# Three projection jobs taken together, tile by tile of h: one change at the seam of two stages

## The chip, the cores and the metric

The kernel runs on the 8 cores of one Trainium2 chip, each core with its own program copy and its own share of the tokens. The time is that of the slowest core, in microseconds (us) on the device. Within a core five engines run their own instruction lists and meet through semaphores: PE (TensorE, matrix products; PEld is its weight load), DVE (VectorE), ACT (ScalarE), POOL (GpSimd) and SP, which here only issues transfers.

## The reference, cut to what matters

The kernel computes one layer of a hybrid decoder. Only its front part is touched: the conditioning vector c gives shift, scale and gate; x is normalised, scaled and shifted to h; and h is multiplied by one wide matrix whose columns are split among the mixers.

```
mod = jax.nn.silu(c) @ ada_w[l] + ada_b[l]
shift, scale, gate = jnp.split(mod[:, None, :], 3, axis=-1)
h = rms_norm(x, norm_pre[l]) * (1.0 + scale) + shift
u = h @ w_in[l]
q, k, v, f_logit, z_rwkv, p_pool, g = jnp.split(u, IN_IDX, axis=-1)
...
qh = rms_norm(heads(q), q_gain) * (HEAD_DIM ** -0.5)
kh = rms_norm(heads(k), k_gain)
...
x = x + gate * rms_norm(y @ w_out[l], norm_post[l])
```

SEQ is 4096, D_MODEL 1024, the wide matrix has 3720 columns.

## The kernel before, in words

The layer is three stages with a barrier between them: `prepare` (weights), `project` (h and u) and `sequence` (the mixers and the output).

`prepare` loads `w_in` in 8 row tiles of 128 through three buffers `wst` and splits each into two fp16 parts, `wh` on ScalarE (L248) and `wl` on VectorE (L325), after VectorE has found the largest value of each row (`row_scale`, L292). At the same time TensorE multiplies the 8 tiles of `ada_w` by silu(c) (L265). SP issues all loads in one order, each held by a semaphore that says its buffer is free. Within the same loops the first block of x is squared (`x_square`, ScalarE), added up (`x_partial`, GpSimd), summed over channels by a matmul with ones (`x_sum`, TensorE, L134), and turned into 1/rms by a root (`x_deviation`, L140) and a reciprocal (`x_inverse`, L146). `gain_factors` makes small scale factors from the q and k gains. When the last adaLN product is there, VectorE adds the bias (L329) and makes the per-channel factors `gcol` and `scol`.

`project` goes over 8 blocks of 512 tokens. For each block VectorE and ScalarE make h in two fp16 parts, `hh` and `hl`, in 8 tiles of 128 channels (`split_h`: `normal` L644 and L652, `h_hi` L566, `h_lo` L658). Then come jobs, each one column group of u: in block 0 four "k" jobs, five "z" jobs and four "v" jobs; odd blocks have q, r, p and g jobs too. A job is 24 matmuls (8 tiles, three part products, L504) into one of two banks `pmm[0]`, `pmm[1]` in turn; v jobs use `pmv` for their second half. ScalarE empties the bank (`evacuate`), VectorE finishes (`finish`), SP stores. Each q or k job is also normalised: squares `sq` and copy `uq` (two halves each) on ScalarE, the mean per head by a matmul into the single bank `pss` (`head_means`, L542), root (`head_std`, L613) and reciprocal (L678) in the single tile `stdb`, the product `qn` (L684) on VectorE, and its split on GpSimd (L774, L776).

Nothing plans at run time: every engine executes the order in which the code is written. The gate row is made at the start of `project`: GpSimd multiplies the identity by each column of `ab` (L756), and TensorE multiplies ones by these diagonals (L546), which spreads the gate over all partitions, ahead of all jobs. Job 0 alone is fed tile by tile: it waits for each piece of h (`early`).

The next block's squares, sum and root start with job 4 (`SQUARE_JOB`) and job 8 (`SUM_JOB`) of each block, and its h pieces with job 9 (`N_JOB`).

Of the kernel before, what the change touches and what calls it, by code (L numbers as in the profile page):

```python
# [148 lines left out]
def prepare(nc, a, m):  # L149

    with ExitStack() as ctx:
# [37 lines left out]
        with nc.Block() as block:  # L189
# [80 lines left out]
            def _(dve):  # L270
# [59 lines left out]

                chain(nc.vector.scalar_tensor_tensor(gcol[:], m.ab[:, KT:2 * KT], 1.0, npre, ALU.add, ALU.mult))
# [14 lines left out]
def project(nc, a, m):  # L346


    with ExitStack() as ctx:
# [104 lines left out]
        with nc.Block() as block:  # L454
# [38 lines left out]
            def _(pe):  # L493
                h, w = (hh, hl), (m.wh, m.wl)

                def products(out, lhs, rhs, early=False):

                    for k in range(KT):
                        if early:

                            pe.wait_ge(hi_done, k + 1)
                            pe.wait_ge(lo_done, k + 1)
# [3 lines left out]
                    return mm  # L506

                def job(n):
# [21 lines left out]
                    else:  # L530
# [3 lines left out]
                                 lambda r, k: h[r][:, side, k, cols], early=(n == 0)).then_inc(mm_done, 1)  # L534
# [9 lines left out]
                pe.wait_ge(gate_set, 1 + KT)  # L544
                for j in range(2):
                    nc.tensor.matmul(pmv[j][:], qn[:, 0:P], stage[2 + j][:], start=True, stop=True).then_inc(gate_mm, 1)  # L546
                for n, (blk, kind, x) in enumerate(jobs):
# [9 lines left out]
                    if j == SUM_JOB and blk + 1 < NB:  # L557
                        x_sum(nc, pe, m, total, px, blk + 1)

            @block.scalar  # L560
            def _(act):
# [9 lines left out]
                def evacuate(n):  # L571
# [3 lines left out]
                    if kind in "qk":  # L575
# [3 lines left out]
                        nc.scalar.activation(sq[:, i % 2, t], pmm[n % 2][:, t], ACT.Square, scale=m.sc[:, 2:3]).then_inc(qk_sq, 1)  # L579
# [3 lines left out]
                    elif kind == "z":  # L583
# [2096 lines left out]
```

## Time and profile before

| | |
|---|---|
| median of the runs | 1548.71 us (3 runs, 1545.89 to 1552.92) |
| the profiled execution, its own time | 1545.33 us |
| its span on the slowest core (core 2) | 1543.5 us (cores: 1530.0 to 1543.5) |
| PE busy | 1381.6 us, 90% of the span |
| DVE, ACT, POOL busy | 64%, 48%, 29% |

The span runs from the first to the last instruction of the slowest core; the own time holds launch work around it. The busy shares are means over three very different stages, so they say little on a change that touches only the first 200 us. Rows below read: start in us, duration in us, engine, line, operation, output <- input, shape, count, and in brackets how long the engine had been idle and what ended that.

### The profile page before, as it was taken

How to read it: one execution, taken by the hardware profiler on the slowest of the kernel's cores; microseconds unless marked ns; L12 is line 12 of the kernel's file. 1: busy time of each engine (PE TensorE's matmuls, PEld its weight loads, DVE VectorE, ACT ScalarE, POOL GpSimd, SP SyncE). 2: the span in 40 equal slices, each digit the busy share in tenths (PEclk: the TensorE clock that was granted, in tenths of full speed). 3: DMA queues.
4: the chain of work that ended last, by engine and by line, in shares of the span. 5: the costliest groups of instructions: out<-in, count | busy, mean ns of one | idle time of the engine just before them, and what ended most of it. 6: DMA issues, size and time to landing. Idle time of an engine off the chain costs nothing. (4 is left out here: it accounts for less than half of the span.)

```text
span 1543.5 us, 29247 instructions; the slowest of 8 cores (1530.0 to 1543.5 us)
## 1 busy us (share of the span) xinstructions
PE 1381.6 (90%) x11499; PEld 1008.4 (65%) x11499; DVE 991.8 (64%) x1783; ACT 739.8 (48%) x1397; POOL 448.6 (29%) x596
## 2 busy tenths in 40 slices
PE   5885989899999999999995359999999996999987
PEld 5882554746565464746473148988888993888853
DVE  3697555535552555535513478989989855999872
ACT  2332323323332333333213757888798543677741
POOL 1011304023121404112103312223313221788932
PEclk9999999999999999999998559999999996999999
DMA  8951151422423162322242222323211145657101
GB/s 270 306 203 55 62 75 67 42 86 62 89 62 90 55 60 91 39 86 63 35 63 59 67 43 63 72 55 80 48 32 41 27 90 111 149 132 190 58 1 55
DMA packets 131285, 128.74 MB, mean 83 GB/s; under 512 B 82726, under 2 KB 109449, under 8 KB 126505
## 3 DMA queue, kind: packets, MB, share of 16 engines
q1 hardware_dynamic: 130925, 126.79, 33.3%
q8 instruction: 91, 1.49, 0.4%
q0 software_dynamic: 224, 0.08, 0.1%
q14 instruction: 45, 0.37, 0.1%
HBM read 90.83 MB, written 36.00 MB: 82 GB/s over the span
## 5 line engine op out<-in xcount | busy, mean ns | idle before, releaser
L504 PE MATMUL pmm<-hh,wh 128*128 128x512 f16 (+3 forms) x832 | 267.0, 334 | 11.3 <-DVE vst L695 6.5
L504 PE MATMUL pmm<-hl,wh 128*128 128x512 f16 (+3 forms) x832 | 266.9, 333 | 0.0
L504 PE MATMUL pmm<-hh,wl 128*128 128x512 f16 (+3 forms) x832 | 266.6, 333 | 0.0
L678 DVE RECIPROCAL stdb<-stdb 128x512 f32<-128x512 f32 (+1 forms) x48 | 122.4, 2550 | 132.5 <-ACT stdb L613 132.5
L774 POOL CAST stage<-qn 128x512 f16<-128x512 f32 (+1 forms) x48 | 24.1, 503 | 504.2 <-DVE qn L684 502.3
L2204 ACT ACTIVATE p<-psc,kfac,sc 128x512 f32<-128x512 f32 x160 | 124.3, 778 | 60.4 <-PE psc L2284 59.5
L2179 POOL TENSOR_TENSOR plo<-p 128x512 f16<-128x512 f32 x116 | 133.7, 1179 | 18.3 <-ACT p L2204 17.9
L504 PEld LDWEIGHTS pmm<-hh,wh 128*128 128x128 f16 x832 | 82.3, 99 | 85.9 <-issue 9.8
L504 PEld LDWEIGHTS pmm<-hl,wh 128*128 128x128 f16 x832 | 82.2, 99 | 76.1 <-issue 12.7
L504 PEld LDWEIGHTS pmm<-hh,wl 128*128 128x128 f16 x832 | 82.2, 99 | 69.1 <-issue 1.9
L2383 DVE TENSOR_REDUCE kfac<-pm 128x1 f32<-128x512 f32 x160 | 104.1, 682 | 8.8 <-PE pm L2257 7.7
L265 PE MATMUL pcol<-ccol,adaw 128*128 128x1 f32 x384 | 82.8, 352 | 25.7 <-DMA adaw<-in_ada_w 25.7
L504 PE MATMUL pmm<-wh,hh 128*128 128x256 f16 (+1 forms) x320 | 95.5, 298 | 9.1 <-ACT stage L596 9.1
L265 PEld LDWEIGHTS pcol<-ccol,adaw 128*128 128x128 f32 x384 | 82.6, 332 | 27.4 <-DMA adaw<-in_ada_w 18.1
L579 ACT ACTIVATE sq<-pmm,sc 128x512 f32<-128x512 f32 (+1 forms) x48 | 27.9, 581 | 144.5 <-PE pmm L504 144.5
L504 PE MATMUL pmm<-wh,hl 128*128 128x256 f16 (+1 forms) x320 | 95.4, 298 | 0.0
L504 PE MATMUL pmm<-wl,hh 128*128 128x256 f16 (+1 forms) x320 | 95.4, 298 | 0.0
L2283 PE MATMUL psc<-qa,ka 128*128 128x128 f16 x640 | 91.4, 220 | 0.5 <-DVE qb L2393 0.5
L2284 PE MATMUL psc<-qb,kb 128*128 128x128 f16 x640 | 91.5, 221 | 0.0
L585 ACT ACTIVATE stage<-pmm,mix 128x512 f32<-128x512 f32 x40 | 27.5, 688 | 130.8 <-PE pmm L504 118.8
L706 DVE SCALAR_TENSOR_TENSOR stage<-carry,mix,stage 128x1 f32<-128x1 f32 x40 | 17.6, 441 | 106.2 <-ACT stage L585 105.8
L2300 PE MATMUL po<-v,p 128*128 128x129 f16 x640 | 76.9, 221 | 6.7 <-DVE plo L2405 4.9
(378 smaller groups left out, 3485.1 us busy)
## 6 DMA issues: line engine op xcount, KB each, us to landing
xt<-in_x SPq DMA_DIRECT2D x32, 512.0 KB, 7.1
wst<-in_w_in SPq DMA_DIRECT2D x8, 1860.0 KB, 18.3
adaw<-in_ada_w SPq DMA_DIRECT2D x8, 1536.0 KB, 15.6
scratch_z<-stage SPq DMA_DIRECT2D x40, 256.0 KB, 2.5
scratch_v<-vst SPq DMA_DIRECT2D x32, 260.0 KB, 8.4
v<-scratch_v SPq DMA_DIRECT2D x8, 1040.0 KB
scratch_k<-stage SPq DMA_DIRECT2D x32, 256.0 KB, 2.6
zf<-scratch_z SPq DMA_DIRECT2D x16, 256.0 KB, 2.7
```

The source lines that it names most:

```text
L265: mm = nc.tensor.matmul(pcol[:, j:j + 1], adaw[:, k % 2, j * P:(j + 1) * P], ccol[:, k:k + 1], start=(k == 0 and j == 0), stop=(k == KT - ...
L504: mm = nc.tensor.matmul(out, lhs(l, k), rhs(r, k), start=(k == 0 and c == 0), stop=(k == KT - 1 and c == 2))
L579: nc.scalar.activation(sq[:, i % 2, t], pmm[n % 2][:, t], ACT.Square, scale=m.sc[:, 2:3]).then_inc(qk_sq, 1)
L585: nc.scalar.activation(stage[s][:], pmm[n % 2][:], ACT.Copy, scale=mix[:, 1, x:x + 1]).then_inc(z_own, 1)
L678: nc.vector.reciprocal(stdb[:, t], stdb[:, t]).then_inc(qk_rec, 1)
L774: nc.gpsimd.tensor_copy(stage16[s][:, 0, t], qn[:, t]).then_inc(qk_hi, 1)
L2179: tt(plo[:, k % NP, :], p32[:, k % NP, :], hi, ALU.subtract).then_inc(lo_p, 1)
L2204: nc.scalar.activation(p32[:, k % NP, :], psc[k % 2][:], ACT.Exp, bias=xb[:, head % SLOTS, t, b:b + 1], scale=m.sc[:, 0:1]).then_inc(exp_d, 1)
L2283: nc.tensor.matmul(out[:, js], ka[slot][:, ks], qa[slot][:, qs], start=not diag, stop=False, skip_group_check=True)
L2284: g = nc.tensor.matmul(out[:, js], kb[slot][:, ks], qb[slot][:, qs], start=False, stop=True, skip_group_check=True)
L2300: nc.tensor.matmul(o[:, oc:oc + VW], hi[:, js], v[head % SLOTS][:, b * CB + j, 0:VW], start=(t % 2 == 0 and b == 0 and j == 0), stop=False ...
L2383: nc.vector.tensor_reduce(mx[:, head % SLOTS, t, q:q + 1], pm[n % NM][:], AX.X, ALU.max).then_inc(pm_d, 1)
```

## The change

It has four parts. The first three jobs of block 0 are taken together: for each tile k of h, TensorE does the three part products of jobs 0, 1 and 2, into `pmm[0]`, `pmm[1]` and `pmv[0]`. The gate row is made behind them, in banks `pmv[1]` and `px`, from diagonals that now lie in the part of `hl` that block 1 uses later, multiplied by `m.ones` (1/1024), for which VectorE multiplies the gate columns by 1024 first; VectorE copies the gate out and makes the tables of the pooling ahead of finishing job 4, and GpSimd fills `vst` instead of VectorE. In `prepare` the gain factors go from before the reduction of weight tile 6 to before that of tile 4, ScalarE's squares stand all behind the fifth `wh`, and root and reciprocal of x go one weight tile ahead. ScalarE's waits for `mix_d`, `v_ones` and `tab_set` go from ahead of all jobs to the jobs that use them.

```diff
@@ prepare, ScalarE
                 for k in range(KT):
-                    if k == KT - 1:
+                    if k == KT - 2:
                         x_deviation(nc, act, m, total, psum, 0)
...
-                    if k >= X_TILE - 1:
-                        for j in range(4 * (k - X_TILE + 1), min(KT, 4 * (k - X_TILE + 2))):
+                    if k == X_TILE - 1:
+                        for j in range(KT):
                             x_square(nc, act, m, total, squares, 0, j)
@@ prepare, VectorE
                 for k in range(KT):
-                    if k == KT - 3:
+                    if k == KT - 5:
                         gain_factors()
+                    if k == KT - 2:
+                        x_inverse(nc, dve, m, total, 0)
                     if k + 1 < KT:
                         row_scale(k + 1)
-                    if k == KT - 2:
-
-                        x_inverse(nc, dve, m, total, 0)
...
+                nc.vector.tensor_scalar(m.ab[:, 2 * KT:3 * KT], m.ab[:, 2 * KT:3 * KT], float(DM), None, ALU.mult)
@@ project
+        gate_rows = hl[:, 1, :, :].rearrange("p k t -> p (k t)").bitcast(F32)[:, 0:DM]
...
+        HEAD_START = 3
+        gate_banks = (pmv[1], px)
+
+        def bank_of(n):
+            return pmv[0] if n == HEAD_START - 1 else pmm[n % 2]
@@ project, TensorE
+                def first_jobs():
+
+                    for k in range(KT):
+                        pe.wait_ge(hi_done, k + 1)
+                        pe.wait_ge(lo_done, k + 1)
+                        for n in range(HEAD_START):
+                            c0 = FOX_W + jobs[n][2] * P
+                            mm = products(bank_of(n)[:], lambda l, k: w[l][:, k, c0:c0 + P], lambda r, k: h[r][:, 0, k, :], (k,))
+                            if k == KT - 1:
+                                mm.then_inc(mm_done, 1)
...
-                pe.wait_ge(gate_set, 1 + KT)
+                first_jobs()
+                pe.wait_ge(gate_set, KT)
                 for j in range(2):
-                    nc.tensor.matmul(pmv[j][:], qn[:, 0:P], stage[2 + j][:], start=True, stop=True).then_inc(gate_mm, 1)
+                    nc.tensor.matmul(gate_banks[j][:], m.ones[:], gate_rows[:, j * 512:(j + 1) * 512], start=True, stop=True).then_inc(gate_mm, 1)
...
-                    job(n)
+                    if n >= HEAD_START:
+                        job(n)
@@ project, ScalarE
-                        nc.scalar.activation(uq[:, i % 2, t], pmm[n % 2][:, t], ACT.Copy, scale=m.sc[:, 2:3]).then_inc(qk_u, 1)
+                        nc.scalar.activation(uq[:, i % 2, t], bank_of(n)[:, t], ACT.Copy, scale=m.sc[:, 2:3]).then_inc(qk_u, 1)
...
-                act.wait_ge(mix_d, 2)
-                act.wait_ge(v_ones, 1)
-                act.wait_ge(tab_set, 5)
@@ project, VectorE
                 for n, (blk, kind, x) in enumerate(jobs):
                     j = n - first[blk]
+                    if n == HEAD_START + 1:
+                        gate_and_tables()
                     finish(n)
@@ project, GpSimd
-                nc.gpsimd.memset(qn[:, 0:P], 1.0).then_inc(gate_set, 1)
+                nc.gpsimd.memset(vst[:], 1.0).then_inc(v_ones, 1)
                 for j in range(KT):
-                    nc.gpsimd.tensor_tensor(stage[2 + j // 4][:, (j % 4) * P:(j % 4 + 1) * P], m.ident[:],
+                    nc.gpsimd.tensor_tensor(gate_rows[:, j * P:(j + 1) * P], m.ident[:],
                                             m.ab[:, 2 * KT + j:2 * KT + j + 1].to_broadcast([P, P]), ALU.mult).then_inc(gate_set, 1)
```

TensorE at the start of `project`, before: the gate matmuls stand first, then job 0 through all its tiles in one bank. Rows give line, operation, output <- inputs and width.

```order
L546 MATMUL pmv<-stage,qn 128x512 x2
L504 MATMUL pmm<-hh,wh 128x512
L504 MATMUL pmm<-hl,wh 128x512
L504 MATMUL pmm<-hh,wl 128x512
L504 MATMUL pmm<-hh,wh 128x512
```

TensorE at the same place in the changed kernel, first tile of h and the start of the second (its job matmuls are at L507 there), with what each row waits for:

```order
L507 MATMUL pmm<-hh,wh 128x512 [waits prepare_p_row_clear,prepare_p_w_in2]
L507 MATMUL pmm<-hl,wh 128x512
L507 MATMUL pmm<-hh,wl 128x512
L507 MATMUL pmm<-hh,wh 128x512
L507 MATMUL pmm<-hl,wh 128x512
L507 MATMUL pmm<-hh,wl 128x512
L507 MATMUL pmv<-hh,wh 128x512
L507 MATMUL pmv<-hl,wh 128x512
L507 MATMUL pmv<-hh,wl 128x512
L507 MATMUL pmm<-hh,wh 128x512 [waits prepare_p_row_clear,prepare_p_w_in2]
```

The two waits are those for the two parts of the tile (the semaphores are reused from `prepare` and carry its names). Behind the eighth tile come the gate matmuls, two normalisation matmuls in a row, and job 3:

```order
L561 MATMUL pmv<-hl,ones_over_channels 128x512 [waits prepare_p_ada_in0]
L561 MATMUL px<-hl,ones_over_channels 128x512
L556 MATMUL pss<-sq,headmean 128x512 [waits prepare_p_silu]
L556 MATMUL pss<-sq,headmean 128x512 [waits prepare_p_w_max,prepare_p_silu]
L507 MATMUL pmm<-hh,wh 128x512 [waits prepare_p_allmax]
```

GpSimd at the start of `project`, before (ISA is a reconfiguration of the engine):

```order
L754 MEMSET qn 128x128
L756 ISA
L756 TENSOR_TENSOR stage<-ident,ab 128x128 x8
L758 IOTA it 128x16
L774 CAST stage<-qn 128x512 [waits prepare_p_w_lo]
```

and in the changed kernel, where the one reconfiguration, the iota and the wide fill stand ahead of the diagonals:

```order
L774 ISA
L774 IOTA it 128x16
L776 MEMSET vst 128x2080
L778 TENSOR_TENSOR hl<-ident,ab 128x128 x8
L794 CAST stage<-qn 128x512 [waits prepare_p_w_lo]
```

VectorE in the changed kernel, from the third normalisation on: gate copies and tables now stand ahead of the first z job (L724 to L727), where before they stood ahead of all jobs.

```order
L702 SCALAR_TENSOR_TENSOR qn<-uq,qkgain,stdb 128x512
L738 COPY gate<-pmv 128x512
L738 COPY gate<-px 128x512
L740 TENSOR_SCALAR past_start<-valid 128x1
L742 TENSOR_SCALAR it<-it,past_start 128x16
...
L751 RECIPROCAL rtab<-rtab 128x32
L724 SCALAR_TENSOR_TENSOR stage<-carry,mix,stage 128x1
L726 COPY carry<-pmm 128x1
L727 SCALAR_TENSOR_TENSOR stage<-pmm,mix,stage 128x511
L696 RECIPROCAL stdb<-stdb 128x512
```

In total TensorE, GpSimd and SP execute the same number of operations as before; VectorE has the one multiplication more and the fill less.

## Rows read from the trace of the kernel before

**Rows 1.** Waits of TensorE, 115 to 760 us: waiter, releaser, total, times, longest

```profile
PE pmv L546 <- POOL stage L756: 17.8, 1, 17.8
PE pmm L504 <- DVE hl L658: 4.6, 1, 4.6
```

**Rows 2.** Timeline of the weight stage, VectorE and TensorE

```profile
60.02 4.03 DVE L292 TENSOR_REDUCE rowmax<-wst 128x1 f32<-128x3720 f32 x1 [2.64 <-DMA wst<-in_w_in]
...
92.31 2.05 PE L134 MATMUL psum<-gate,ones_over_channels 128*128 128x512 f32 x2
...
94.16 20.48 PE L265 MATMUL pcol<-ccol,adaw 128*128 128x1 f32 x96
...
114.68 0.18 DVE L329 TENSOR_TENSOR ab<-pcol,cols 128x24 f32<-128x24 f32 x1 [1.41 <-PE pcol L265]
```

**Rows 3.** Timeline of GpSimd at the start of the projection

```profile
125.96 6.44 POOL L756 TENSOR_TENSOR stage<-ident,ab 128x128 f32<-128x128 f32 x8 [7.06 <-issue]
```

**Rows 4.** Timeline of VectorE: gate copies, fill of vst, last table operation

```profile
137.21 1.28 DVE L724 COPY gate<-pmv 128x512 f32<-128x512 f32 x2
138.87 1.79 DVE L725 MEMSET vst<- 128x2080 f16 x1 [0.38 <-issue]
...
142.01 0.35 DVE L739 RECIPROCAL rtab<-rtab 128x32 f32<-128x32 f32 x1
```

**Rows 5.** Groups of GpSimd: a fill, count, total us, mean ns

```profile
L1196 POOL MEMSET X<- 128x1024 f32 x16 | 15.2, 950 | 19.1 <-PE bank L1589 18.9
```

**Rows 6.** Timeline of VectorE: low pieces of h tiles 0, 4, and 6 with 7

```profile
122.08 0.68 DVE L658 TENSOR_TENSOR hl<-h,hh 128x512 f16<-128x512 f32 x1
...
131.26 0.88 DVE L658 TENSOR_TENSOR hl<-h,hh 128x512 f16<-128x512 f32 x1
...
135.82 1.47 DVE L658 TENSOR_TENSOR hl<-h,hh 128x512 f16<-128x512 f32 x2
```

**Rows 7.** Timeline of TensorE at its start in the projection

```profile
132.45 3.78 PE L546 MATMUL pmv<-stage,qn 128*128 128x512 f32 x4 [17.81 <-POOL stage L756]
...
136.03 0.63 PE L504 MATMUL pmm<-hh,wh 128*128 128x512 f16 x1
...
136.45 0.63 PE L504 MATMUL pmm<-hl,wh 128*128 128x512 f16 x1
...
138.54 0.38 PE L504 MATMUL pmm<-hl,wh 128*128 128x512 f16 x1
...
138.76 0.38 PE L504 MATMUL pmm<-hh,wl 128*128 128x512 f16 x1
```

**Rows 8.** The same of core 5

```profile
127.75 3.68 PE L546 MATMUL pmv<-stage,qn 128*128 128x512 f32 x4 [17.83 <-POOL stage L756]
131.26 0.38 PE L504 MATMUL pmm<-hh,wh 128*128 128x512 f16 x1
```

**Rows 9.** Timeline of one normalisation: matmul, ScalarE, VectorE

```profile
153.43 1.02 PE L542 MATMUL pss<-sq,headmean 128*128 128x512 f32 x2
154.29 0.38 PE L504 MATMUL pmm<-hh,wh 128*128 128x512 f16 x1
...
154.79 0.69 ACT L613 ACTIVATE stdb<-pss,eps 128x512 f32<-128x512 f32 x1
...
155.51 3.35 DVE L678 RECIPROCAL stdb<-stdb 128x512 f32<-128x512 f32 x1 [1.79 <-ACT stdb L613]
158.90 0.75 DVE L684 SCALAR_TENSOR_TENSOR qn<-uq,qkgain,stdb 128x512 f32<-128x512 f32 x1
```

**Rows 10.** Timeline later in block 0: VectorE, ScalarE, TensorE

```profile
171.64 0.75 DVE L684 SCALAR_TENSOR_TENSOR qn<-uq,qkgain,stdb 128x512 f32<-128x512 f32 x1
...
173.07 0.73 DVE L709 SCALAR_TENSOR_TENSOR stage<-pmm,mix,stage 128x511 f32<-128x511 f32 x1
...
177.41 0.69 ACT L585 ACTIVATE stage<-pmm,mix 128x512 f32<-128x512 f32 x1 [1.17 <-DMA scratch_z<-stage]
...
187.09 1.02 PE L134 MATMUL px<-inv_rms,ones_over_channels 128*128 128x512 f32 x2
```

More of the change, by code:

```diff
@@ L494, in _, with products @@
                 h, w = (hh, hl), (m.wh, m.wl)
[L496 to L502, printed above, removed]
+                def products(out, lhs, rhs, tiles=range(KT)):
+                    for k in tiles:
                         for c, (l, r) in enumerate(((0, 0), (0, 1), (1, 0))):
@@ L533, in job @@
                         products(pmm[n % 2][:, 0:cols.stop - cols.start], lambda l, k: w[l][:, k, c0:c0 + P],
-                                 lambda r, k: h[r][:, side, k, cols], early=(n == 0)).then_inc(mm_done, 1)
+                                 lambda r, k: h[r][:, side, k, cols]).then_inc(mm_done, 1)
                 def head_means(i):
@@ L557, in _ @@
                     if j == SUM_JOB and blk + 1 < NB:
+                        if blk == 0:
+                            pe.wait_ge(gate_out, 2)
                         x_sum(nc, pe, m, total, px, blk + 1)
@@ L589, in evacuate @@
                     elif kind == "p":
-                        if i:
-                            act.wait_ge(p_free, i)
+                        act.wait_ge(*((p_free, i) if i else (tab_set, 5)))
                         nc.scalar.activation(pb[:], pmm[n % 2][:, 0:E], ACT.Copy, scale=m.sc[:, 2:3])
@@ L597, in evacuate @@
                     elif kind == "v":
+                        if i == 0:
+                            act.wait_ge(v_ones, 1)
                         wait_free(act, n)
@@ L715, in finish, with gate_and_tables @@
                             .then_inc(ready[s], 1)
+                def gate_and_tables():
+                    dve.wait_ge(gate_mm, 2)
+                    for j in range(2):
+                        nc.vector.tensor_copy(m.gate[:, j * 512:(j + 1) * 512], gate_banks[j][:]).then_inc(gate_out, 1)
+                    dve.wait_ge(tab_made, 1)
+                    nc.vector.tensor_scalar(past_start[:], m.valid[:, STRIDE - 2:STRIDE - 1], float(HALO), None, ALU.mult).then_inc(tab_set, 1)
+                    dve.wait_ge(tab_set, 1)
+                    nc.vector.tensor_scalar(it16[:], it16[:], past_start[:, 0:1], None, ALU.add).then_inc(tab_set, 1)
+                    dve.wait_ge(tab_set, 2)
+                    for g, wn in enumerate(WINDOWS):
+                        hs, k = slice((g % 2) * 64, (g % 2) * 64 + 64), g // 2
+                        nc.vector.tensor_scalar(pweight[hs, k:k + 1], m.sc[hs, 2:3], -float(wn), None, ALU.mult)
+                        g_set = nc.vector.tensor_scalar(rtab[hs, k, :], it16[hs, :], float(wn), 1.0 / wn, ALU.min, ALU.mult)
+                        if g % 2:
+                            g_set.then_inc(tab_set, 1)
+                    dve.wait_ge(tab_set, 4)
+                    nc.vector.reciprocal(rtab[:], rtab[:]).then_inc(tab_set, 1)
                 nc.vector.memset(carry[:], 0.0).then_inc(carry0, 1)
@@ L721, in _ @@
                 split_h(0, range(KT))
-                dve.wait_ge(gate_mm, 2)
-                for j in range(2):
-                    nc.vector.tensor_copy(m.gate[:, j * 512:(j + 1) * 512], pmv[j][:]).then_inc(gate_out, 1)
-                nc.vector.memset(vst[:], 1.0).then_inc(v_ones, 1)
-                dve.wait_ge(tab_made, 1)
-                nc.vector.tensor_scalar(past_start[:], m.valid[:, STRIDE - 2:STRIDE - 1], float(HALO), None, ALU.mult).then_inc(tab_set, 1)
-                dve.wait_ge(tab_set, 1)
-                nc.vector.tensor_scalar(it16[:], it16[:], past_start[:, 0:1], None, ALU.add).then_inc(tab_set, 1)
-                dve.wait_ge(tab_set, 2)
-                for g, wn in enumerate(WINDOWS):
-                    hs, k = slice((g % 2) * 64, (g % 2) * 64 + 64), g // 2
-                    nc.vector.tensor_scalar(pweight[hs, k:k + 1], m.sc[hs, 2:3], -float(wn), None, ALU.mult)
-                    g_set = nc.vector.tensor_scalar(rtab[hs, k, :], it16[hs, :], float(wn), 1.0 / wn, ALU.min, ALU.mult)
-                    if g % 2:
-                        g_set.then_inc(tab_set, 1)
-                dve.wait_ge(tab_set, 4)
-                nc.vector.reciprocal(rtab[:], rtab[:]).then_inc(tab_set, 1)
                 dve.wait_ge(fb_in, 16)
@@ L753, in _ @@
             def _(pool):
-                nc.gpsimd.memset(qn[:, 0:P], 1.0).then_inc(gate_set, 1)
-                for j in range(KT):
-                    nc.gpsimd.tensor_tensor(stage[2 + j // 4][:, (j % 4) * P:(j % 4 + 1) * P], m.ident[:],
-                                            m.ab[:, 2 * KT + j:2 * KT + j + 1].to_broadcast([P, P]), ALU.mult).then_inc(gate_set, 1)
                 nc.gpsimd.iota(it16[:], pattern=[[1, HALO]], base=1, channel_multiplier=0,
                                allow_small_or_imprecise_dtypes=True).then_inc(tab_made, 1)
+                nc.gpsimd.memset(vst[:], 1.0).then_inc(v_ones, 1)
+                for j in range(KT):
+                    nc.gpsimd.tensor_tensor(gate_rows[:, j * P:(j + 1) * P], m.ident[:],
+                                            m.ab[:, 2 * KT + j:2 * KT + j + 1].to_broadcast([P, P]), ALU.mult).then_inc(gate_set, 1)
                 steps = [0]
```

4 lines of the change are left out of this document (3 added, 1 removed).

## The prediction

> **What bounds the kernel now.** I read the waits of TensorE first, then the timeline of the first 215 us engine by engine, because the diff touches only the weight stage and the first block of the projection. The waits [rows 1] say that TensorE, once the projection runs, hardly idles: between 115 and 760 us there are two stalls that matter. It waits 17.8 us for GpSimd, which makes the diagonals of the gate row, before its first matmul, and 4.6 us for the last pieces of h at the edge from block 0 to block 1. So a projection job is worth its TensorE time, and the place to look is the 17.8 us.
>
> The timeline of the weight stage [rows 2] shows what ends it: VectorE reaches the sum of `pcol` and `cols` at 114.68 after 1.41 us of idle time released by TensorE, whose last 96 adaLN matmuls run from 94.16 to 114.64. They follow the matmul over the squares of x (92.31), which stands right behind the fifth adaLN round; it does not wait for GpSimd there. The stage ends when TensorE's adaLN rounds end, not when VectorE does.
>
> **The weight stage, part by part.** Moving the gain factors, the squares of x, their root and the reciprocal ahead changes nothing on TensorE's chain, so I price it at 0. The cover: the gain factors (six tiny instructions) go to where VectorE idles 2.64 us for a weight tile [rows 2]; the root now stands ahead of the seventh `wh`, and so waits until the matmul of 92.31 is through (94.4); its reciprocal, the last reduction and the last three `wl` pieces follow at 95.2, and with the same durations they end near 111, still before 114.64. If all of it came 3.7 us later the cover would be gone; a gain is excluded, since TensorE's rounds keep their place and their DMA slots (the waits that free weight and adaLN tiles are on pieces that do not move). The added multiplication of 8 columns by 1024 stands on the path behind 114.68: between 0.05 us (pipelined) and 0.2 us (like its neighbour, 0.18); I take 0.1.
>
> **GpSimd at the start of the projection.** Its eight diagonal products run from 125.96 to 132.40, behind 7.06 us of "issue" time [rows 3]. Now an iota (0.15) and the fill of `vst` (2080 fp16 columns) come first. VectorE's fill of that size takes 1.79 [rows 4]; GpSimd's fill of 1024 columns takes 0.95 [rows 5], so 1.9 here. The 7.06 us belong to a reconfiguration ahead of the first real operation, and the instruction order shows one of them before and one after, so: 118.9 + 7.1 + 0.15 + 1.9 + 6.4 = 134.5. Bounds: 127.4 if the gap vanishes, 141.6 if it comes twice.
>
> **The first three jobs.** The pieces of tile 0 are complete at 122.76, of tile 4 at 132.14, of tile 7 at 137.29 [rows 6]: 2.3 us a tile at first, 1.7 at the end. TensorE can therefore begin at 122.9 instead of 132.45. It has 3 jobs x 24 = 72 matmuls of 512 columns. Their spacing is 0.427 us at first and 0.216 later [rows 7], that is 1.2 and 2.4 GHz. On the slowest core the first matmul stood at 132.45 and the spacing halved near 137.9, after 5.4 us; core 5 went from 127.75 to 131.26 and was at the short spacing by then, at most 3.5 us [rows 8]. With 5.4 us: 12.7 matmuls until 128.3, the other 59.3 x 0.216 = 12.8, end E = 141.1. With 3.5 us: E = 140.2. In neither does it catch up with the tiles (tile 7 would be reached at 139.2, it is there at 137.3), so VectorE's pace costs nothing. E = 141.0. Before, job 2 ended at 153.43 [rows 9]. The gain at this point is 12.4 us.
>
> **What is given back.** I follow the queues from E to the matmul over the squares of block 1, which stood at 187.09 [rows 10] and from which on both kernels have the same order and state.
> - The gate matmuls now stand behind E: 2 float32 matmuls of 512 columns. The one on the normalisation sums takes 0.86 at the fast clock (153.43 to 154.29, [rows 9]), so 1.7. GpSimd is done at 134.5, so no wait.
> - Normalisation matmul 0, formerly between jobs 1 and 2, now comes after E: 0.86.
> - Normalisation matmul 1 needs the root of number 0, as `pss` is one bank. From matmul to root 1.06, from root to the release of its reader 0.82; less the 0.86 that the matmul itself takes, a stall of 1.0.
> - Then job 3 (5.2 us) runs from E + 4.5. Three banks are full at once and are emptied through one chain: root 0.6 to 0.8, reciprocal 3.39, product 0.75 [rows 9], for each k job one after the other. `uq` has two halves, so ScalarE empties bank `pmv` only after product 0 (E + 7.9), bank of job 3 after product 1 (E + 13.4). Job 4 runs E + 10.5 to 15.7, job 5 E + 16.6 to 21.7: both find their bank free, with about 2 us to spare.
> - VectorE ends product 2 at E + 18.9, then copies the gate (1.28) and makes the tables: from the end of the fill (140.66) to 142.36 is 1.7 [rows 4]. So it reaches the first z job at E + 22.0, which takes 1.0 (0.73 for the long piece [rows 10], the rest for two one-column ones). Job 6 needs that stage tile: ready E + 23.0, TensorE free at E + 21.7, stall 1.3.
> - Product 3 ends at E + 27.0 and the second z job is finished at 28.4; job 7 needs it, stall 0.3. Store of the first z: it landed at 177.41, 5.0 us after product 3 ended at 172.39 [rows 10]; now E + 32.1, so ScalarE empties job 6 late and job 8 stalls 0.1.
> - GpSimd's seven additions for block 1 start after split 3 and end at E + 38.8; TensorE reaches its matmul at E + 39.0. That is 0.2 us of margin.
> Sum: 1.7 + 0.86 + 1.0 + 1.3 + 0.3 + 0.1 = 5.3. Gain at the end of block 0: 12.4 - 5.3 = 7.1, less 0.1 for the multiplication: 7.0 us. Behind it nothing differs: the 4.6 us before block 1 hang on this matmul and move with it. The profiled execution took 1545.33 us with a span of 1543.5 and would become 1538.3; the median shown, 1548.71, lies 3.4 above it. I forecast 1548.7 - 7.0 = 1541.7.
>
> **Rivals.**
> (a) The chain behind the three jobs is looser than I have it: the wake-ups overlap, the tables take less, TensorE reaches 2.4 GHz early. If none of the stalls (2.7 us) came and E were 140.2, the gain is 10.4: 1538.3. For it: my stalls of 1.0 to 1.3 are differences of long sums. Against: the two-half `uq` and the single `stdb` are certain, and 4.1 us a job is what they measure.
> (b) Something behind the chain is later still: GpSimd's additions (margin 0.2) or a second 7 us gap (gate matmuls then wait 0.6), and VectorE's split slowed by GpSimd (its subtraction goes from 0.68 to 0.88, [rows 6]). One or two of these cost 1 to 4 us: gain 3 to 6, about 1544.
> (c) The other side: TensorE stays at 1.2 GHz through the first jobs because it changes bank after every third matmul. Then the 72 matmuls take 30.7 us, E = 153.6, 12.6 later than forecast, the gain of 7.0 turns into a loss of 5.6: 1554.3. It decides from the moment the spacing halves: at 142.2 instead of 128.3 the change is worth nothing. For it: nothing in this trace has three banks in rotation. Against: between jobs the bank changes as well and the spacing of 0.216 holds. The Trainium skill, "TensorE: Matmul & The Clock Gate", section "A second HAM failure mode: psum-queue depth-cycling", says that a kernel cycling through banks idled for moments often enough that its clock swung between the two levels; by that rule this rival is the likely one. No run here shows it yet, and the rows give a third matmul in the same bank no gap at all, so I leave it a small chance.
> (d) The change does nothing, since the weight stage sets the start and a wait moves elsewhere: 1548.7. Against: 122.9 against 132.45 is read directly.
>
> **How the numbers follow.** 0.5% of 1548.7 is 7.7 us, about what a measurement of this kernel can tell from no change, and my 7.0 lies just under it. Chances: forecast (gain 6 to 8) 0.50, (a) 0.24, (b) 0.17, (c) 0.06, (d) 0.03. Of the forecast's case about a third lands above 7.7, by its own spread and by that of the medians (the runs shown span 7 us), so faster by over 0.5%: 0.24 + 0.17 = 0.41, of (b) none. Slower by over 0.5% needs (c) to last through a fourth job (another 5.2): 0.04 with the spread. The rest, 0.55, lies within. The forecast's own range is 1538.5 to 1545; leaving out (c) and the far end of (a) gives 1536.5 to 1547.
>
> **What would show it.** First matmul of the projection near 122.9 and 9.5 us ahead of before; its spacing halves within 6 us; last of the 72 near 141; GpSimd's products end near 134.5 with one gap of 7; the wait on the first root 1 us, on the first z stage 1.3 us; the matmul over the squares of block 1 near 180.0 against 187.09; the sum in the weight stage at 114.7 as before, with more idle time ahead of it. I am wrong if the spacing of 0.427 goes past 130, if that last matmul waits for GpSimd by more than 1 us, or if the 4.6 us at the edge of block 1 grow.

## The result, and the profile after

The changed kernel takes 1541.9 us in the median of 13 runs (1537.2 to 1545.1), the kernel before 1549.5 in ten runs beside it (1543.4 to 1552.9): a ratio of 0.9954 with a 95% interval of 0.9937 to 0.9972, that is 7.1 us less (4.3 to 9.8). Some executions of any of these kernels, as three more of before at 1670.8 to 1682.1, fall in a slower state of the chip at a lower clock, and all times in this document leave them out. 1541.7 was forecast, 7.0 less. The profiled execution took 1543.58 us. From its profile, first the span and then the engines:

```profile
span 1541.5 us, 29248 instructions; the slowest of 8 cores (1526.4 to 1541.5 us)
...
PE 1385.6 (90%) x11499; PEld 1011.9 (66%) x11499; DVE 987.8 (64%) x1783; ACT 739.8 (48%) x1397; POOL 450.2 (29%) x596
```

The waits of TensorE from 115 to 760 us, which answer to [rows 1]:

```profile
PE pmm L507 <- ACT hh L584: 8.3, 1, 8.3
PE pmm L507 <- ACT stage L615: 6.6, 3, 2.8
PE pmm L507 <- DVE vst L713: 5.8, 3, 4.5
PE pmm L507 <- DVE hl L676: 4.6, 1, 4.6
PE pmm L507 <- DVE stage L727: 2.9, 2, 2.0
PE pss L556 <- ACT stdb L634: 1.3, 3, 0.9
```

The 17.8 us for GpSimd have become 8.3 us for the first piece of h. The 4.6 us at the edge of block 1 are as before. New are a wait of 0.9 us for `stdb` behind the three jobs and those for two z stage tiles (2.9 us). The rows for `stage` L615 and `vst` are not new: before they read 6.3 and 5.8 us.

VectorE at the end of the weight stage, beside [rows 2]:

```profile
96.82 3.35 DVE L146 RECIPROCAL gate<-gate 128x512 f32<-128x512 f32 x1
...
115.11 0.18 DVE L328 TENSOR_TENSOR ab<-pcol,cols 128x24 f32<-128x24 f32 x1 [2.67 <-PE pcol L265]
115.32 0.17 DVE L330 TENSOR_SCALAR ab<-ab 128x8 f32<-128x8 f32 x1
115.40 0.16 DVE L331 SCALAR_TENSOR_TENSOR gcol<-ab,cols 128x8 f32<-128x8 f32 x1
```

VectorE idles 2.67 us instead of 1.41 ahead of the sum of `pcol` and `cols`, and the sum is no earlier. The added multiplication costs 0.08, the distance to the next row. The reciprocal of x stands at 96.82, 1.6 later than forecast, so that some of the cover is gone, but not all.

TensorE through the first three jobs, beside [rows 7]:

```profile
123.42 0.59 PE L507 MATMUL pmm<-hh,wh 128*128 128x512 f16 x1 [8.35 <-ACT hh L584]
...
127.21 0.59 PE L507 MATMUL pmm<-hh,wh 128*128 128x512 f16 x1
127.63 0.38 PE L507 MATMUL pmm<-hl,wh 128*128 128x512 f16 x1
127.85 0.38 PE L507 MATMUL pmm<-hh,wl 128*128 128x512 f16 x1
...
141.05 1.02 PE L561 MATMUL pmv<-hl,ones_over_channels 128*128 128x512 f32 x2
...
142.77 1.02 PE L556 MATMUL pss<-sq,headmean 128*128 128x512 f32 x2
144.66 1.10 PE L556 MATMUL pss<-sq,headmean 128*128 128x512 f32 x2 [0.87 <-ACT stdb L634]
145.59 0.38 PE L507 MATMUL pmm<-hh,wh 128*128 128x512 f16 x1
```

The starts lie 0.42 apart until 127.63 and 0.22 apart from there on: by this spacing, 1.2 and then 2.4 GHz, the clock rises 4.2 us after the first matmul, and stays up through some 60 matmuls in three banks. (The granted clock that the profile gives reads 1.00 in the slow part too, from 123 to 128 us, so the low level at the start is read from the spacing alone; so it is before and in the job-by-job order below.) GpSimd, beside [rows 3]:

```profile
126.14 0.14 POOL L774 IOTA it<- 128x16 f32 x1 [9.07 <-issue]
126.24 1.82 POOL L776 MEMSET vst<- 128x2080 f16 x1
128.04 6.26 POOL L778 TENSOR_TENSOR hl<-ident,ab 128x128 f32<-128x128 f32 x8
```

The products end at 134.3, long before TensorE asks for them at 141.05. Then the later part of block 0, which answers to [rows 10]; the SPq row groups four z stores, of which the first is issued at 170.23:

```profile
163.90 0.39 PE L507 MATMUL pmm<-hh,wh 128*128 128x512 f16 x1 [0.89 <-DVE stage L727]
...
167.14 0.75 DVE L702 SCALAR_TENSOR_TENSOR qn<-uq,qkgain,stdb 128x512 f32<-128x512 f32 x1
...
170.23 8.16 SPq L487 DMA_DIRECT2D scratch_z<-stage  x4
...
174.75 0.69 ACT L605 ACTIVATE stage<-pmm,mix 128x512 f32<-128x512 f32 x1 [3.01 <-DMA scratch_z<-stage]
...
176.47 0.39 PE L507 MATMUL pmm<-hh,wh 128*128 128x512 f16 x1 [2.04 <-DVE stage L727]
...
181.66 1.06 PE L134 MATMUL px<-inv_rms,ones_over_channels 128*128 128x512 f32 x2
```

TensorE waits 0.89 us ahead of job 6, not at all ahead of job 7, and 2.04 us ahead of job 8. The last is the step that differs from the forecast of 0.1: the first z store is issued at 170.23 and ScalarE may use its tile again only at 174.75, 4.5 us later; before it was 2.7 us (174.73, and 177.41 in [rows 10]).

**The measure of the experiments.** The spans of cores and runs differ by more than most terms here. So I time, on each core, from the sum of `pcol` and `cols` (VectorE) to the reciprocal that ends the norm of block 1 (L146 on `inv_rms`, right behind the matmul over the squares), and take the mean of 8 cores. I call it the stretch; the expectations call it M or the time from the sum. It begins at the end of the weight stage and so says nothing on `prepare`. Before it is 73.6 us (73.0 to 74.5), after 68.8 (67.9 to 70.0): 4.8 less. What follows agrees: from that reciprocal to that of block 7 523.9 and 525.4 us, from there to the end 829.6 and 828.0, within the scatter of cores.

### The profile page after: what moved, and what is told of

It is laid out like the page before. It is cut to its first block and busy times, and to the rows that moved or that the text cites. A ratio compares the mean times of both kernels' runs of the same rounds, so it can differ in the third digit from the quotient of the medians.

```text
span 1541.5 us, 29248 instructions; the slowest of 8 cores (1526.4 to 1541.5 us)
## 1 busy us (share of the span) xinstructions
PE 1385.6 (90%) x11499; PEld 1011.9 (66%) x11499; DVE 987.8 (64%) x1783; ACT 739.8 (48%) x1397; POOL 450.2 (29%) x596
## 5 line engine op out<-in xcount | busy, mean ns | idle before, releaser
L507 PE MATMUL pmm<-hh,wh 128*128 128x512 f16 (+3 forms) x824 | 264.9, 334 | 24.1 <-ACT hh L584 8.3
L507 PE MATMUL pmm<-hl,wh 128*128 128x512 f16 (+3 forms) x824 | 264.6, 333 | 0.0
L507 PE MATMUL pmm<-hh,wl 128*128 128x512 f16 (+3 forms) x824 | 264.5, 333 | 0.0
L507 PEld LDWEIGHTS pmm<-hh,wh 128*128 128x128 f16 x824 | 81.8, 99 | 97.9 <-ACT hh L584 13.6
L507 PEld LDWEIGHTS pmm<-hl,wh 128*128 128x128 f16 x824 | 81.7, 99 | 73.8 <-issue 11.6
L507 PEld LDWEIGHTS pmm<-hh,wl 128*128 128x128 f16 x824 | 81.8, 99 | 68.1 <-issue 1.9
L265 PE MATMUL pcol<-ccol,adaw 128*128 128x1 f32 x384 | 82.9, 352 | 26.3 <-DMA adaw<-in_ada_w 26.2
L507 PE MATMUL pmm<-wh,hh 128*128 128x256 f16 (+1 forms) x320 | 95.6, 299 | 9.4 <-ACT stage L615 9.4
L265 PEld LDWEIGHTS pcol<-ccol,adaw 128*128 128x128 f32 x384 | 82.6, 332 | 28.0 <-DMA adaw<-in_ada_w 17.4
L507 PE MATMUL pmm<-wl,hh 128*128 128x256 f16 (+1 forms) x320 | 95.4, 298 | 0.0
L507 PE MATMUL pmm<-wh,hl 128*128 128x256 f16 (+1 forms) x320 | 95.1, 297 | 0.0
L724 DVE SCALAR_TENSOR_TENSOR stage<-carry,mix,stage 128x1 f32<-128x1 f32 x40 | 16.1, 403 | 105.1 <-ACT stage L605 104.7
```

The costliest lines, as they stand in the source:

```text
L265: mm = nc.tensor.matmul(pcol[:, j:j + 1], adaw[:, k % 2, j * P:(j + 1) * P], ccol[:, k:k + 1], start=(k == 0 and j == 0), stop=(k == KT - ...
L507: mm = nc.tensor.matmul(out, lhs(l, k), rhs(r, k), start=(k == 0 and c == 0), stop=(k == KT - 1 and c == 2))
```

## Experiments

**Undoing the part in `prepare`.** Everything else of the change stays.

```diff
-                    if k == KT - 2:
+                    if k == KT - 1:
                         x_deviation(nc, act, m, total, psum, 0)
...
-                    if k == KT - 5:
+                    if k == KT - 3:
                         gain_factors()
```

> The changed kernel with only the weight stage put back (gain factors, squares, root and reciprocal of x at their old places; the multiplication by 1024 stays). M is the time from the sum of pcol and cols in the weight stage to the reciprocal of 1/rms of block 1, mean over the 8 cores: 73.6 us before, 68.8 in the changed kernel. Theory (TensorE's adaLN rounds end the weight stage): M stays at 68.8 within 0.5 and the sum still waits for TensorE, only with 1.4 us of idle time ahead of it in place of 3.0. Rival (the moves are worth something): VectorE becomes the last to arrive, and the idle time ahead of the sum vanishes on some core.

One execution took 1539.25 us; the stretch is 68.6, as it should be, and VectorE still idles 0.6 to 2.3 us ahead of the sum on every core, where it idles 2.1 to 3.6 in the changed kernel. The part in `prepare` is worth nothing: TensorE ends the stage in both, and the sum stands at 112.5 us in the mean of the cores here, at 112.9 in the changed kernel and at 112.2 before.

**Gate copies and tables later.** VectorE makes them ahead of finishing job 6, not job 4.

```diff
-                    if n == HEAD_START + 1:
+                    if n == 6:
                         gate_and_tables()
```

> The changed kernel with gate copies and tables moved from ahead of finishing job 4 to ahead of finishing job 6, where VectorE waits anyway. Theory (what is given back is VectorE's chain: tables delay the first z job and product 3, and product 3 the store that holds ScalarE): the stalls before job 6 (0.9 us) and job 8 (2.0 us on the slowest core) both go, M falls from 68.8 to about 66.0, and the whole kernel gains 2.8 us on the changed one. Rival (the late landing of the first z store has its own cause, two stores side by side): only the stall before job 6 goes, the one before job 8 stays near 2 us, M about 67.9.

1538.1 us, a ratio to before of 0.9942 (0.9921 to 0.9962). The stretch is 65.2 on all cores (standard deviation 0.09), 3.6 less than after. Waits of TensorE on core 2, 110 to 200 us:

```profile
PE pmm L507 <- ACT hh L584: 8.3, 1, 8.3
PE pss L556 <- ACT stdb L634: 0.9, 1, 0.9
PE pmm L507 <- DVE hl L676: 0.3, 1, 0.3
```

Both waits for z stage tiles are gone, so those 2.9 us hang on VectorE's extra work in that place. The stretch came out 0.8 below what I expected; the section on the store says what became of the stall ahead of job 8.

**Matrix order of the first three jobs.** The head start alone, job by job: job 0 fed tile by tile, jobs 1 and 2 behind it.

```diff
-                    for k in range(KT):
-                        pe.wait_ge(hi_done, k + 1)
-                        pe.wait_ge(lo_done, k + 1)
-                        for n in range(HEAD_START):
+                    for n in range(HEAD_START):
+                        for k in range(KT):
+                            if n == 0:
+                                pe.wait_ge(hi_done, k + 1)
+                                pe.wait_ge(lo_done, k + 1)
```

> The changed kernel, but the first three jobs run one after the other (job 0 waits for each tile of h, jobs 1 and 2 follow), all else the same. Theory (the gain is that TensorE works on three jobs while VectorE makes the tiles): job 0 ends near 138.5, jobs 1 and 2 take 5.2 us each, the three end near 149 in place of 141 on the slowest core, M = 68.8 + 8 = 77, slower than before by 3 us, and by more if the thin stream of job 0 (three matmuls per tile) keeps TensorE at 1.2 GHz: up to 82. Rival (the gain comes from no longer waiting for GpSimd's diagonals, not from taking the jobs together): M stays below 71.

1553.7 us, a ratio to before of 1.0051 (1.0026 to 1.0075), and a stretch of 78.3: slower than before. TensorE on core 2:

```profile
130.56 0.59 PE L507 MATMUL pmm<-hh,wh 128*128 128x512 f16 x1 [0.98 <-DVE hl L677]
130.94 0.63 PE L507 MATMUL pmm<-hl,wh 128*128 128x512 f16 x1
131.37 0.63 PE L507 MATMUL pmm<-hh,wl 128*128 128x512 f16 x1
132.98 0.59 PE L507 MATMUL pmm<-hh,wh 128*128 128x512 f16 x1 [0.97 <-DVE hl L677]
...
138.09 0.55 PE L507 MATMUL pmm<-hl,wh 128*128 128x512 f16 x1
138.48 0.38 PE L507 MATMUL pmm<-hh,wl 128*128 128x512 f16 x1
```

With three matmuls for each tile, one tile in 2.2 to 2.4 us, the spacing stays at 0.43 until 138.1, 16.7 us after the first matmul at 121.40, against 4.2 us in the changed kernel; over the cores it is 16 to 20 against 2.5 to 5.9. To put three jobs on each tile is therefore the part that pays, 9.5 us of the stretch, both by filling the waits and by bringing the short spacing early. How much each of the two gives was not separated.

**A warm clock.** Eight matmuls of 512 columns ahead of the first jobs, while TensorE waits for h. Their result is thrown away.

```diff
+                for _ in range(8):
+                    nc.tensor.matmul(pss[:], m.wh[:, 0, 0:P], m.wh[:, 0, 0:BT], start=True, stop=True)
                 first_jobs()
```

> The changed kernel with 8 matmuls of 512 fp16 columns added on TensorE ahead of the first jobs, into the bank of the normalisation sums, which nobody reads. They fill the 3.7 us in which TensorE waits for the first tile. Theory (in the first three jobs TensorE is behind VectorE only because of its low clock at the start): the spacing of 0.427 us ends some 4 us earlier, the three jobs then end one tile (1.9 us) behind the last piece of h: 1.2 us earlier than in the changed kernel on the slowest core, M from 68.8 to 67.8. Rival (TensorE idles between tiles now and falls back to the low spacing): the 0.427 spacing comes back behind the third tile, M 68.8 or more.

The profiled execution took 1534.2 us; the stretch is 67.1. On core 2:

```profile
118.72 3.41 PE L559 MATMUL pss<-wh 128*128 128x512 f16 x8 [4.17 <-PEq L82]
122.89 0.38 PE L507 MATMUL pmm<-hh,wh 128*128 128x512 f16 x1 [0.76 <-ACT hh L586]
123.10 0.38 PE L507 MATMUL pmm<-hl,wh 128*128 128x512 f16 x1
```

The spacing is short from the first matmul of the jobs on; TensorE now catches up with the tiles and waits 0.3 us for each of three. But the wait for `stdb` behind the three jobs comes 29.5 to 29.6 us behind the sum, where it comes at 29.5 to 30.4 in the changed kernel: the slow start costs that one 0.1 to 0.2 us in the mean, since VectorE's tiles hold the kernel with the short spacing back. Of the 1.8 us won, 1.2 are in the stall ahead of job 8, which was 0.3 to 1.3 (mean 0.7, against 1.95), as the store took 2.8 to 3.8 us. The short spacing doesn't explain that, and the gain that I expected came for another reason than mine.

**Two jobs instead of three**, with the tables late.

```diff
-        HEAD_START = 3
+        HEAD_START = 2
```

> As the kernel with late tables (M = 65.2), but only two jobs are taken together. Theory: 48 matmuls do not fill VectorE's pace, TensorE ends them 1.3 us behind the last piece of h, 2 us earlier than three jobs, but has the third job (5.2 us) still to do: M = 65.2 + 3.2 = 68.4, less up to 0.9 since only two banks are full at once. Rival (with two of three matmul slots used TensorE falls back to 1.2 GHz between tiles): M above 70.

The profiled execution took 1554.0 us, in a later batch of runs in which the kernel before took 1564.8. That batch is slower behind block 1, where the reciprocals of blocks 1 and 7 lie 534 to 537 us apart instead of 521 to 525, while the first matmul still comes 8.3 us behind the sum, so I compare stretches across batches. The stretch is 67.9 against 65.2 with three: the third job is worth 2.7 us. With two, TensorE waits 0.7 to 1.0 us for most of the later tiles, but the spacing halves within 5.5 us on all cores and stays short.

**Tables behind the first z job.**

```diff
+                    finish(n)
                     if n == HEAD_START + 1:
                         gate_and_tables()
-                    finish(n)
```

> The changed kernel with gate copies and tables one step later: behind finishing job 4 but still ahead of normalising the fourth job. Theory (the stall before job 8 comes from product 3 being late, the one before job 6 from the first z job being late): the stall before job 6 (0.9) goes, product 3 stays where it was, the stall before job 8 grows to about 2.8, M stays at 68.8 within 0.6. Rival (the late landing of the first z store comes from the first z job being finished late): both stalls go, M near 66.

1558.8 us in that same batch; the stretch is 67.6, between the two theories, and so for neither. The stall ahead of job 6 fell from 0.89 to 0.24 as expected, but that ahead of job 8 didn't grow to 2.8: it was 1.4 to 1.9. TensorE was there earlier by the 0.65, yet VectorE's product 3 was 0.4 earlier too (51.7 us behind the sum on core 5, against 52.1), and the store took 3.6 to 4.1 us instead of 4.0 to 4.8. A store that takes another time in each kernel for the same 256 KB was what remained to be explained.

**What makes the store slow.** I first took it for the three stores (one k, two z) that stand in the queue together. But before has the same three together: both answers hold 0.79 MB. Transfers of core 2 in the changed kernel, 169.5 to 175 us, in 40 slices (busy share of the 16 DMA engines in tenths, then GB/s), and queue q8, which carries program code:

```profile
DMA  0000000018999998999999983000000000000000
GB/s 0 0 0 0 0 0 0 0 52 313 335 320 454 335 395 328 343 387 343 358 387 357 387 305 112 15 15 30 22 22 30 30 15 30 30 15 30 30 15 0
...
q8 instruction: 1, 0.02, 1.5%
...
scratch_z<-stage SPq DMA_DIRECT2D x2, 256.0 KB, 4.5
```

Fifteen engines' worth is through after some 2.2 us at 350 GB/s; then a tail of 2 us runs at 15 to 30 GB/s, one engine's rate (350 / 16 is 22). In front of the tail, in time, lies one packet of program code, 16 KB. The records do not say on which of the 16 engines a packet went, so that the code and the late share went over the same one is my reading of the tail and not shown. By the records of the packets on all 8 cores, this fetch begins 0.55 to 1.03 us behind the issue of the first z store and takes 1.3 to 1.9 us, and the store takes 4.0 to 4.8. Before, it begins 3.6 to 4.3 us behind the issue; the store takes 2.6 to 3.0 on six cores (3.5 and 4.0 on two, cause open). With the tables late it begins 2.6 to 3.4 us behind, and the store takes 2.6 to 2.7 on seven cores (3.4 on the eighth, cause open). In the warm kernel it begins 0.2 to 0.4 us ahead, and the store takes 2.8 to 3.8. The fetch keeps its distance to TensorE's work: 8.1 to 8.8 us ahead of the matmul over the squares before, and 10.3 to 11.0 after on the six cores whose clock stayed up, which is the same plus the stall of 1.5 to 2.3. So it is tied to TensorE's place in its program. I tested that with narrow matmuls, which only lengthen the program:

```diff
+                for _ in range(24):
+                    nc.tensor.matmul(pss[:, 0:32], m.wh[:, 0, 0:P], m.wh[:, 0, 0:32], start=True, stop=True)
                 first_jobs()
```

> The changed kernel with 24 matmuls of 32 columns ahead of the first three jobs (their result is thrown away; their place is the 8.3 us in which TensorE waits for h). They are there to put 48 more instructions (matmul and weight load each) in front of TensorE's program, so that a fetch of TensorE's program code, if it is tied to TensorE's place in its program, comes about 5.2 us earlier against the work (a job of 24 matmuls takes 5.2). In the changed kernel a fetch of 16 KB begins 0.55 to 1.03 us after the issue of the first z store on all 8 cores, and that store takes 4.0 to 4.8 us; before, the fetch begins 3.6 to 4.3 us after it and the store takes 2.6 to 3.0 on six cores. Theory (the code fetch delays one of the 16 engines of the store): the fetch now begins about 4.5 us ahead of the issue, the store takes 2.6 to 2.9, the stall of TensorE before job 8 falls from 2.0 to 0.1 to 0.5, and the time from the sum of pcol and cols to the reciprocal for block 1 falls from 68.8 to about 66.9 (a warmer clock at the start could take up to 1 more). Rival (the store is slow because three stores stand abreast in the queue, or because of where the z stage tiles come ready): the store still takes 4.0 to 4.8, the stall stays at 1.8 to 2.2, and the time is 67.8 to 68.8.

> The same with 8 matmuls of 32 columns, 16 instructions more in front of TensorE's program, so that the fetch comes 1.7 us earlier: about 0.7 to 1.1 us ahead of the issue of the first z store. Theory (the code fetch is what delays it): a fetch takes 0.9 to 1.9 us, so it ends about when the store's first packets leave; the store takes 2.7 to 3.5 and the stall before job 8 is 0.1 to 1.2. In the kernel with 8 full matmuls for warming, which moved it alike, the store took 2.8 to 3.75. Rival (three stores abreast): 4.0 to 4.8 and a stall of 1.8 to 2.2.

With 24 of them the fetch begins 4.2 to 4.8 us ahead of the issue, where a job of 24 matmuls (5.2 us) would put it, and the first z store is issued 55.1 to 55.6 us behind the sum, as in the changed kernel (55.1 to 56.0). Around that store only the place of the fetch differs. The store takes 2.6 to 3.0 us on all cores, the stall ahead of job 8 is 0.2 to 0.55, and the stretch is 66.7. The transfers of core 2 at the same place (165 to 170.5) have no q8 row and no tail:

```profile
GB/s 0 0 0 0 0 0 0 0 231 357 335 365 328 373 425 343 357 417 343 402 372 417 402 224 30 0 0 0 0 0 0 0 0 0 0 0 0 0 0 0
...
scratch_z<-stage SPq DMA_DIRECT2D x3, 256.0 KB, 2.6
```

and TensorE starts job 8 so:

```profile
168.35 0.69 ACT L607 ACTIVATE stage<-pmm,mix 128x512 f32<-128x512 f32 x1 [1.20 <-DMA scratch_z<-stage]
...
170.08 0.39 PE L507 MATMUL pmm<-hh,wh 128*128 128x512 f16 x1 [0.23 <-DVE stage L729]
```

With 8 of them the fetch begins between 0.45 us ahead of the issue and 0.3 behind, the store takes 2.9 to 3.7, the stall is 0.4 to 1.2 and the stretch 67.4. Both runs decide for the place of the fetch as the cause: three stores still stand together in them. Single executions took 1532.3 and 1535.3 us beside one of before at 1545.2.

The Trainium skill, "Runtime: NRT & Kernel Launch", section "Instruction fetch mechanics", says that each engine's program is refilled in blocks of 16 KiB, 256 instructions, over a DMA queue, while the block before is executed, and that this costs little. The trace agrees on the size (16384 bytes a packet), and on the cost as far as TensorE did not wait for the code itself; but 1.65 us of stall (1.95 against 0.30) came by way of a store that happened to be under way.

**The best version.** Tables late, the warm clock, and the first normalisation matmul ahead of the gate matmuls.

```diff
                 first_jobs()
+                head_means(0)
                 pe.wait_ge(gate_set, KT)
...
-                    if n and family[jobs[n - 1][1]] == "qk":
+                    if n > 1 and family[jobs[n - 1][1]] == "qk":
                         head_means(nth[n - 1])
```

> Three edits on the changed kernel together: gate copies and tables ahead of finishing job 6, the 8 warming matmuls ahead of the first tile, and the gate matmuls behind normalisation matmul 0 instead of ahead of it, so that TensorE makes the gate row while ScalarE takes the first root. Theory: M = 65.2 (tables late) - 1.2 (the three jobs end one tile behind the last piece of h) - 0.9 (the wait on the first root is filled) = 63.1, the ratio to the kernel before near 1 - (73.6 - 63.1) / 1548 = 0.993. Rival (with TensorE 2 us earlier the chain of the three normalisations is late again): M stays above 64.2 and job 4 or 5 waits for its bank.

1547.2 us where before takes 1564.8 in the same batch: a ratio of 0.9889 (0.9867 to 0.991), better than both kernels. The stretch is 64.0, 9.6 less than before. I expected 63.1; the 0.9 too much is about what is missing of the 1.2 that I took for the earlier end of the three jobs, of which the warm clock alone had given 0.1 to 0.2. TensorE waits for no z stage tile here, though the stores are slow again: the fetch begins 2.3 to 2.8 us behind the issue of the first z store, which lands 2.7 to 4.6 us after its issue, and the second one takes 4.3 to 4.9. In the kernel with late tables a fetch at 2.6 already left both fast on most cores, so how late a fetch must be to do no harm stays open. The ratio says 17.4 us (14.1 to 20.8), so at least 4 come from elsewhere. The last part of the program, from the reciprocal of block 7 on, takes 825 to 826 us in the three kernels that have extra matmuls and no other edit, and 828 to 830 before, after and in the first two experiments. In the batch of the best version it takes 828 us there and 830 and 832 in the two others. Every later fetch of code is moved by them too; whether that is the cause wasn't tried.

## Why the prediction was right, and where it wasn't

The mechanism came as forecast: TensorE starts on the pieces of h and gives part of the gain back behind the three jobs. But the sum holds one term that was far off, the store ahead of job 8, and that the time came out within 0.2 us (1541.7 against 1541.9) is luck: the stretch became 4.8 us shorter in the mean of the cores and 5.9 on core 2, not 7.0. Step by step, on core 2:

- **Weight stage: 0.** Right; undoing it changed nothing. The multiplication is 0.08 instead of 0.1. VectorE has 2.67 us to spare where my times (end near 111, TensorE at 114.64) left some 3.6.
- **GpSimd: products end at 134.5.** 134.3, with one gap ahead of the first operation. But the gap is 9.07 us and not the 7.06 that I carried over; as the fill of `qn` is gone, it also begins earlier (at 117.07 instead of 118.90), and the two cancel. On the 8 cores the first operation stands 11.2 to 11.8 us behind the sum before and 11.0 to 12.0 after, so the end came out right for a reason that my sum did not have.
- **First three jobs.** First matmul 8.3 us behind the sum (forecast 122.9 - 114.68 = 8.2). The short spacing came 4.2 us after it, not 5.4, and E lies 25.9 us behind the sum instead of 26.3. The gain there is 12.8 instead of 12.3 (12.4 less the multiplication).
- **The chain behind E.** Gate matmuls 1.7 and normalisation matmul 0.86 as forecast; first root 0.87 instead of 1.0; job 3 at E + 4.5, job 4 at E + 10.6, job 5 at E + 16.6, all as forecast; the first z stage 0.89 instead of 1.3; job 7 nothing instead of 0.3. The tables did take longer (2.2 us against 1.7), but the small z operations overlap. GpSimd's last addition for block 1 ends at 181.52, 0.14 us ahead of the matmul over the squares (forecast 0.2).
- **Job 8: 0.1 forecast, 2.0 measured.** This is the step that failed. I carried over 5.0 us from the end of product 3 to the landing; it was 6.9, as the store took 4.5 us from its issue instead of 2.7. Product 3 ended 0.2 earlier than forecast, so the store landed 1.6 later; TensorE arrived 0.5 us earlier than I had it, and the two make up the stall. The runs with narrow matmuls show why: a fetch of TensorE's own code met the store. It can't be read from durations of rows before, only from where q8 stands in time: there the fetch was at 178.5, 8.6 us ahead of the matmul at 187.09, a place that I moved in time against the stores and didn't follow.
- **Sum.** From the end of one matmul to the start of the next the three gaps of TensorE are 1.0, 1.05 and 2.2 us, each some 0.15 more than the idle time in brackets; with 1.7 for the gate and 0.86 for the normalisation they make 6.9 given back instead of 5.3. 12.8 - 6.9 = 5.9 of the forecast 7.0 on core 2. The mean over cores is 4.8, since core 2 was one of those with a long slow start before (its stretch was 0.6 above the mean), and since two cores lost the clock after the stall.

That last happened on cores 5 and 7. TensorE on core 5, and its table by stretches (length, busy time and count, granted clock, DMA share, GB/s):

```profile
176.08 0.39 PE L507 MATMUL pmm<-hh,wh 128*128 128x512 f16 x1 [1.97 <-DVE stage L727]
...
176.96 0.59 PE L507 MATMUL pmm<-hl,wh 128*128 128x512 f16 x1
177.34 0.63 PE L507 MATMUL pmm<-hh,wl 128*128 128x512 f16 x1
...
180.32 0.42 PE L507 MATMUL pmm<-hh,wh 128*128 128x512 f16 x1
180.58 0.38 PE L507 MATMUL pmm<-hl,wh 128*128 128x512 f16 x1
```

```profile
165.00:174.00 9.00, 9.00 (x43) 1.00 0.25 88
174.00:182.00 8.00, 6.03 (x21) 0.79 0.18 67
```

After 1.97 us of stall and 0.9 us of work the clock falls to 1.2 GHz until 180.3; these two cores have stretches of 70.0 against 68.4 for the mean of the other six. Of the 32 cores that stalled 1.3 to 2.3 us there (after, `prepare` undone, tables behind the first z, jobs one by one), three fell: these two, and core 1 of the job-by-job order after 2.27 us. Stalls of 2.31, 2.22 and 2.15 on other cores did not do it, and no core fell in the other kernels, where that stall is 1.3 us at most. So the stall invites it at most; whether it causes it stays open.

The account closes: from after to the run with 24 narrow matmuls the mean stall ahead of job 8 goes from 1.95 to 0.30, and 1.6 us on two of eight cores (0.4 in the mean) go too, together 2.05 of the 2.08 us measured. The whole kernel's times can't tell these sizes apart: 4.8, 5.9 and the forecast 7.0 all lie in 4.3 to 9.8.

Of the rivals, (a) is not what happened, though its 10.4 us are nearly what the tables-late order gives (8.4) once the z stalls are gone. (b), something later behind the chain, is right in kind, with the store in the place of GpSimd; the gain of 5.9 on core 2 is in its range. (c) is excluded: the spacing halves at 127.63 while three banks take turns after every third matmul, and no bank change after that shows a gap. The Trainium skill, "TensorE: Matmul & The Clock Gate", section "A second HAM failure mode: psum-queue depth-cycling", ties the swinging clock to short idle moments between groups; this kernel cycles through banks without such moments and keeps its clock, and the job-by-job order, with a moment of 0.7 to 1.0 us ahead of every tile, keeps the low one for 16.7 us on core 2. (d) is excluded by the ratio.

## What to carry to other kernels

When an engine waits for pieces that come one by one, let each piece serve as many jobs as there are free banks. Here three jobs a piece filled the waits and brought TensorE to its short spacing early, while one job a piece left the kernel slower than with no head start. Then follow the chain behind the new start with its stage tiles and stores, and keep wide side work (here 3.5 us of copies and tables on VectorE) out of the place where that chain is longest. When work moves in time, look also at where the packets of program code fall: they move with their engine's program, not with the transfers that they can hold up.

## What the runs showed of the hardware

- A fetch of 16 KB of program code took 0.9 to 2.0 us in block 0. In the four kernels in which it began 0.2 to 1.6 us behind the issue of a 256 KB store (after, `prepare` undone, jobs one by one, tables behind the first z), with three stores together in the queue, that store took 3.6 to 4.8 us on all 32 cores; with the fetch 4.2 to 4.8 us ahead it took 2.6 to 3.0.
- On core 2, three matmuls in each 2.2 to 2.4 us kept TensorE at a spacing of 0.43 us for 16.7 us; ten in a row, in the changed kernel, were followed by 0.22 after 4.2.
- After a stall of 2.0 to 2.3 us at the short spacing, the granted clock fell to half for 3.4 us on 3 of 32 cores.
- Operations of VectorE on two columns took 1.10 and 1.17 us while GpSimd was busy (L303 and L305 before, GpSimd from 86.25 to 91.76) and 0.17 and 0.16 in their new place; nothing hung on it.
- GpSimd stands for 7 to 10 us ahead of its first operation in `project` behind the fill of `qn` or, where that is gone, behind the reduction of `bnd`, and whether it is an iota or a product: on core 2 7.06 before, and 9.07 after from an earlier last instruction, so that it begins at 126.0 and 126.1.
